# A query matrix half kept in SBUF, a gather ring of 17 slots instead of 25, and a new order of dots and weighted sums

## The chip, the cores and the metric

The kernel runs on one core of a Trainium2 chip. The metric is the device time of one execution in microseconds (us). Three runs of the kernel before took 2245.85, 2249.71 and 2253.37 us; the median is 2249.71 us. The profile is of one execution, which itself took 2249.71 us; its span from the first to the last instruction is 2247.4 us.

## The reference

One layer of a streaming encoder, over 512 prompt tokens with 16 learned meta tokens ahead of them and over 64 tokens of a second sequence with a cache of 512 rows. All is float32, width 1024.

```python
h = rms_norm(x, norm1_gain)
q, k, v, logf, hq, hk, hlogf, hi, hg = mixer_projections(h, w_in, ...)   # 1024 x 3080
att = fox_prompt(q, k, v, logf)              # 8 heads, attention with forget gates
o, S = hgrn_prompt(hq, hk, hlogf, hi)        # 4 heads, recurrence with a 128 x 128 state
x = x + concat(att, hgrn_output(o, hg)) @ w_out
h2 = rms_norm(x, norm2_gain)
# peer_ffn(h2): 8 heads, 16384 experts of one neuron each
q = (h2 @ w_query).reshape(T, 8, 2, 128)     # w_query: 1024 x 2048
s = einsum('thcd,hcnd->thcn', q, sub_keys)   # 128 keys per half
# the top 16 of each half, the 256 sums of pairs, the top 16 of these -> eidx, top_s
gate = softmax(top_s)
act = gelu(einsum('thkd,td->thk', expert_u[eidx], h2))
x = x + einsum('thk,thkd->td', gate * act, expert_v[eidx])
y = rms_norm(x, final_norm_gain)
```

For each token 128 rows of `expert_u` and 128 rows of `expert_v` are fetched by index, each row 4 KB. These rows are most of what the kernel moves.

## The kernel before

The tokens are worked in five tiles: tile 0 holds the 64 tokens of the second sequence and the 16 meta tokens, tiles 1 to 4 hold 128 prompt tokens each. The input projection of all tiles comes first. Then a loop over stages `t` = 0 to 4 runs attention and recurrence of tile `t`, `w_out`, the norm, the query projection, the scores against the keys, and the choice of experts (top-k, all on DVE). The last instruction of the choice, line 1569, writes the tile's indices to `idx_all`; the semaphore `chosen` then lets POOL fetch rows. The experts of tile `t-1` are worked off within stage `t`, and those of tile 4 after the last stage.

**Gathers.** POOL issues one indirect DMA per column of indices: 128 rows of 4 KB, one to each partition, 512 KB into one slot of a ring in SBUF (`ring`, 25 slots of 512 KB; lines 552 for u and 558 for v). A tile has 128 columns of u and 128 of v, tile 0 64 of each, since two groups of four heads lie side by side in its 128 partitions. Gather number i waits until slot i - 25 has been read (`slot_free`). No gather of a tile can be issued before that tile's `chosen`.

**Dots.** For each column of u, DVE multiplies the slot with h2 (held in the PSUM tensor PC) and sums (line 1323, `some_dots`). When all of a tile are done, ACT applies gelu (line 778), DVE multiplies with the gates (`weights`, line 1340), and ACT copies the result in strips (`strip_weights`, line 751).

**Weighted sums.** For each column of v, ACT writes a small diagonal matrix (line 758, `diagonals`, eight buffers), and PE multiplies it with the slot into the PSUM tensor PD (line 984, `weighted_quads`, always four columns together, a quad). PE frees the slots.

**The order** is written out by hand in three tables: `DOT_PLACES` says how many of 128 dots stand at which place of the next stage on DVE, `LEFT_PLACES` and `NEXT_PLACES` do the same for quads on PE and diagonals on ACT. The places, in order, are `start`, `head0` to `head7` (attention, after each head's scores), `levels`, `masks`, `gram1`, `gram2` (recurrence), `norm` (after its state update), `out` (DVE, during the `w_out` product), `rows` (after `w_out`), `pq0` and `pq1` (after each half of the query product), and `top` (during the choice). Each engine works in program order, so a dot or a quad whose row has not landed holds up what stands behind it. POOL issues gathers in the order of these tables. In the kernel before, 82 dots of a full tile stand at `start` to `gram2`, 14 at `out` and 32 at `rows`; 10 quads of tile t-1 stand at `top` of stage t, and the 22 left over stand at `start` to `gram2` of stage t+1.

**Weights.** `w_out` (8 blocks of 512 KB) and the query matrix (16 blocks) are streamed in every stage by SP's queue through a ring of five slots (`load_w_out`, `streamed`, line 1173). A block is asked for when the block five places ahead of it has been used.

## Time and profile before

| | |
|---|---|
| median of 3 runs | 2249.71 us |
| the profiled execution, its span | 2249.71 us, 2247.4 us |
| PE, DVE, ACT, POOL busy | 54%, 56%, 17%, 51% |
| moved by DMA | 738.82 MB, mean 329 GB/s |
| of it by POOL's queue (gathers, mostly) | 621.39 MB |
| of it by SP's queue | 116.43 MB |
| granted TensorE clock, mean | 0.737 |

The shares of busy time are means over parts that differ: the first 440 us hold the input projection and stage 0, and have no gathers; then come stages 1 to 4, which end with the choice of their tile; then the experts of tile 4. In the rows below an interval between two choices is one stage.

### The profile page before, as it was taken

To read this page: it belongs to the slowest core of one execution; us is meant where nothing else is said; L and a number is where in the kernel's file an instruction comes from. 1 tells how busy PE (TensorE), PEld (TensorE's weight loads), DVE (VectorE), ACT (ScalarE), POOL (GpSimd) and SP (SyncE) were. 2 spreads that over 40 slices of the span, in tenths; PEclk is the share of its full clock that TensorE was granted. 3 is DMA by queue.
4 is the path that set the end of the run, shared out by engine and by line. 5 is a ranking of instruction groups with operands and counts; after the bars stand their busy time and mean duration, and the time that the engine had idled before them with its cause. 6 is when DMAs were issued, how large, how long until landed. Compare 5 with 4: busy or idle time off the path is not lost.

```text
span 2247.4 us, 15720 instructions
## 1 busy us (share of the span) xinstructions
PE 1224.5 (54%) x4932; PEld 535.6 (24%) x4932; DVE 1260.8 (56%) x2795; ACT 371.6 (17%) x1034; POOL 1145.6 (51%) x1189
## 2 busy tenths in 40 slices
PE   4899976336771456734554673556567232223454
PEld 2544442124320133201123220122322000000110
DVE  3345131686597697874437787444878655565001
ACT  1222111021130111211112121111112100001211
POOL 3012100172327764537776453777645377777772
PEclk9799997655995677966657797577679555556887
DMA  9212317397959999979999996999999699999997
GB/s 334 85 57 77 130 45 244 109 408 283 362 186 352 409 398 403 410 273 409 409 409 397 412 410 258 409 409 409 407 411 410 252 410 409 409 410 409 411 409 303
DMA packets 208434, 738.82 MB, mean 329 GB/s; under 512 B 23664, under 2 KB 25952, under 8 KB 207200
## 3 DMA queue, kind: packets, MB, share of 16 engines
q0 software_dynamic: 170400, 621.39, 70.1%
q1 hardware_dynamic: 37952, 116.43, 13.9%
q8 instruction: 40, 0.66, 0.1%
q14 instruction: 42, 0.34, 0.0%
HBM read 721.49 MB, written 15.70 MB: 328 GB/s over the span
## 4 chain that ended last, share of the span: by engine, by line
DVE 24%; DMA 23%; PE 20%; POOL 15%; issue 6%; ACT 2%; DVEq 0%; POOLq 0%; ACTq 0%
DMA arena<-peer_expert_v,idx_v 10%; POOL arena L552 8%; DMA arena<-peer_expert_u,idx_all 7%; POOL arena L558 7%; PE PB L1173 5%; DVE arena L1323 5%; PE PD L904 4%; DMA lev<-peer_w_query 4%; PE PD L984 2%; DMA lev<-w_out 2%; DVE lev L1519 2%; DVE lev L1528 2%; DVE w L1456 1%; PE PA L1173 1%; PE PA L1124 1%
## 5 line engine op out<-in xcount | busy, mean ns | idle before, releaser
L552 POOL DMA_INDIRECT arena<-peer_expert_u,idx_all x576 | 544.1, 945 | 509.9 <-DVE idx_all L1569 222.2
L1323 DVE SCALAR_TENSOR_TENSOR arena<-arena,PC 128x1024 f32<-128x1024 f32 x576 | 675.9, 1218 | 162.9 <-DMA arena<-peer_expert_u,idx_all 156.2
L558 POOL DMA_INDIRECT arena<-peer_expert_v,idx_v x576 | 548.5, 952 | 269.4 <-issue 144.3
L984 PE MATMUL PD<-arena,diag_v 128*32 128x512 f32 x1792 | 371.1, 900 | 573.0 <-DMA arena<-peer_expert_v,idx_v 499.6
L984 PEld LDWEIGHTS PD<-arena,diag_v 128*32 128x32 f32 x1792 | 81.9, 142 | 818.6 <-issue 818.2
L758 ACT ACTIVATE diag_v<-consts,gate_all 128x32 f32<-128x32 f32 x576 | 135.6, 309 | 487.1 <-PE PD L984 363.9
L1173 PE MATMUL PB<-lev,rows_t 128*128 128x512 f32 (+1 forms) x320 | 171.6, 694 | 30.1 <-DMA lev<-w_out 14.0
L904 PE MATMUL PD<-arena 128*128 128x512 f32 x384 | 175.3, 612 | 0.0
L1388 DVE TENSOR_TENSOR PA<-PA,consts 128x128 f32<-128x128 f32 (+4 forms) x56 | 14.0, 250 | 258.7 <-PE PA L1042 258.4
L984 PE MATMUL PA<-arena,diag_v 128*32 128x512 f32 x512 | 86.1, 804 | 78.8 <-DMA arena<-peer_expert_v,idx_v 78.8
L1173 PEld LDWEIGHTS PB<-lev,rows_t 128*128 128x128 f32 (+1 forms) x320 | 66.7, 217 | 130.6 <-issue 80.2
L904 PEld LDWEIGHTS PD<-arena 128*128 128x128 f32 x384 | 73.3, 196 | 86.2 <-issue 85.3
L798 ACT ACTIVATE w<-PA,small 64x576 f32<-64x576 f32 (+5 forms) x48 | 25.3, 528 | 392.5 <-DVE small L1391 386.8
L1173 PE MATMUL PA<-lev,rows_t 128*128 128x512 f32 (+1 forms) x160 | 77.3, 612 | 18.5 <-DMA lev<-peer_w_query 18.5
L1583 DVE TENSOR_TENSOR lev<-lev,PD 128x1024 f32<-128x1024 f32 x1 | 1.2, 1222 | 127.6 <-PE PA L984 127.6
L1124 PE MATMUL PA<-lev 128*128 128x128 f32 x248 | 45.4, 355 | 30.5 <-DVE w L1456 30.4
L1061 PE MATMUL PB<-v_pr,w 128*128 128x64 f32 (+1 forms) x224 | 47.6, 351 | 24.7 <-ACT w L817 24.7
L1042 PE MATMUL PA<-k_pr,qa 128*16 128x16 f32 (+5 forms) x96 | 37.5, 490 | 41.9 <-issue 41.9
L984 PEld LDWEIGHTS PA<-arena,diag_v 128*32 128x32 f32 x512 | 19.4, 128 | 146.4 <-issue 146.4
L1061 PEld LDWEIGHTS PB<-v_pr,w 128*128 128x128 f32 (+1 forms) x224 | 39.4, 244 | 57.8 <-ACT w L817 29.5
L1124 PEld LDWEIGHTS PA<-lev 128*128 128x128 f32 x248 | 41.9, 261 | 40.9 <-DVE w L1456 21.4
L1323 DVE DVE_READ_ACCUMULATOR arena<-arena,PC 128x1 f32 x576 | 47.7, 83 | 0.0
(266 smaller groups left out, 1369.7 us busy)
## 6 DMA issues: line engine op xcount, KB each, us to landing
lev<-peer_w_query SPq DMA_DIRECT2D x80, 512.0 KB, 9.5
lev<-w_out SPq DMA_DIRECT2D x40, 512.0 KB, 9.5
arena<-w_in SPq DMA_DIRECT2D x8, 2048.0 KB, 14.4
arena<-peer_expert_u,idx_all POOLq DMA_INDIRECT x576, 10.7
arena<-peer_expert_v,idx_v POOLq DMA_INDIRECT x576, 17.9
arena<-w_in POOLq DMA_DIRECT2D x4, 2048.0 KB, 8.7
act<-staged SPq DMA_DIRECT2D x4, 1796.0 KB
staged<-arena POOLq DMA_DIRECT2D x7, 1024.0 KB, 4.8
```

The lines of the kernel that those rows point to most:

```text
L552: pool.indirect_dma_start(slot, None, peer_expert_u[0], bass.IndirectOffsetOnAxis(ap=idx_all[:, k:k + 1], axis=0)).then_inc(arrived, 16)
L558: pool.indirect_dma_start(slot, None, peer_expert_v[0], bass.IndirectOffsetOnAxis(ap=idx_v[:, k:k + 1], axis=0)).then_inc(arrived, 16)
L758: return eng.activation(diag_v[:, at * STRIP:(at + 1) * STRIP], consts[:, C_FOLD:C_FOLD + STRIP], ACT.Copy, scale=gate_all[:, k:k + 1])
L904: last = pe.matmul(out, x[:, c * P:(c + 1) * P], weights[:, c, :], start=(c == 0), stop=(c == DC - 1))
L984: ins = pe.matmul(psum[c * STRIP:(c + 1) * STRIP, half * 512:(half + 1) * 512], diag_v[:, at * STRIP:(at + 1) * STRIP], ring[v_place[n + i ...
L1042: last = pe.matmul(score_psum(a, n)[0:m, k0:k1], qa[:, h * P + q0:h * P + q0 + m], keys[:, h, k0:k1], start=True, stop=True)
L1061: last = pe.matmul(attended(t)[0:m, h * HD:(h + 1) * HD], w2[0:k, at:at + m], value_rows(t, q0, i, k, h // (HEADS // KV_HEADS)), start=(i ...
L1124: pe.matmul(psum[:, l * P:(l + 1) * P], both, both, start=True, stop=True)
L1173: last = pe.matmul(out[:, half * 512:(half + 1) * 512], rows_t[:, c % DC * P:c % DC * P + n], w_out_sb[:, slot, half * 512:(half + 1) * 51 ...
L1323: eng.scalar_tensor_tensor(out=slot, in0=slot, scalar=1.0, in1=h2_dots[:, :], op0=ALU.mult, op1=ALU.mult, accum_out=out).then_inc(free, 1)
L1519: eng.max_index(idx[:, i, 0:8], val[:, i, 0:8], values[i])
L1528: last = eng.max_index(idx[:, i, 8:16], val[:, i, 8:16], left[i])
```

## The change

Half of the query matrix stays in SBUF. The eight slots that hold it are taken from the ring of gathers, which goes from 25 slots to 17; the arena keeps its size of 25 slots. POOL loads the eight blocks once, in stage 0, after the stores that free this part of the arena. In each stage the first half of the query product reads them there, and SP streams 16 blocks instead of 24.

The second half of the query product goes to PC instead of PA. PC holds h2 for the dots of the previous tile, so all of these must be done before: the tables put all 128 dots at `start` to `gram2`, gelu comes before the recurrence's output, and `weights` at `norm`. Of a full tile's 32 quads, 20 stand in the stage in which its dots are done (2 at each of `norm`, `rows`, `pq0`, `pq1`, and 12 at `top`) and 12 are left over for the next stage. All 16 quads of tile 0 fit into stage 1.

```diff
-RING = 25
+RING = 17
-DOT_PLACES = [("start", 8)] + [(f"head{h}", 7) for h in range(HEADS)] + [
-    ("levels", 5), ("masks", 5), ("gram1", 4), ("gram2", 4), ("out", 14), ("rows", 32)]
+DOT_PLACES = [("start", 9)] + [(f"head{h}", 11) for h in range(HEADS)] + [
+    ("levels", 8), ("masks", 9), ("gram1", 7), ("gram2", 7)]
...
-NEXT_PLACES = [("top", 10)]
+NEXT_PLACES = [("norm", 2), ("rows", 2), ("pq0", 2), ("pq1", 2), ("top", 12)]
...
-        arena = sb("arena", [P, RING * D])
+        arena = sb("arena", [P, (RING + DC) * D])
...
+        w_query_sb = arena[:, DC * D:2 * DC * D].rearrange("p (c n) -> p c n", c=DC)
+
-        ring = [arena[:, n * D:(n + 1) * D] for n in [*range(2 * DC, RING), *range(2 * DC)]]
+        ring = [arena[:, n * D:(n + 1) * D] for n in [*range(2 * DC, DC + RING), *range(DC)]]
...
+            def load_w_query(c):
+                pool.dma_start(w_query_sb[:, c, :], peer_w_query[0, c * P:(c + 1) * P, 0:D]).then_inc(wq_in, 16)
...
+                if t:
+                    gelu(t - 1)
                 if t > 1:
...
+                if t == 0:
+                    pe.wait_ge(wq_in, 16 * DC)
                 nq = P if t else N_SAMPLE
                 pe.wait_ge(x1_ready, t + 1)
-                for c in range(DC, 2 * DC):
-                    streamed(c, PB[0:nq, :], nq)
+                for half in range(2):
+                    for c in range(DC):
+                        last = pe.matmul(PB[0:nq, half * 512:half * 512 + 512], rows_t[:, c * P:c * P + nq],
+                                         w_query_sb[:, c, half * 512:half * 512 + 512], start=(c == 0), stop=(c == DC - 1))
+                last.then_inc(pq_done, 1)
                 weighted_quads(PD, t, "pq0")
                 pe.wait_ge(ho_evac, t + 1)
-                for c in range(2 * DC, 3 * DC):
-                    streamed(c, PA[0:nq, :], nq)
+                if t:
+                    pe.wait_ge(u_free, columns_of(t - 1)[-1] + 1)
+                for c in range(DC, 2 * DC):
+                    last = streamed(c, PC[0:nq, :], nq)
                 weighted_quads(PD, t, "pq1")
...
                 item_sigmoids(t, "norm")
+                if t:
+                    eng.wait_ge(top_done, t)
+                    weights(t - 1)
...
-                some_dots(t, "out")
...
-                some_dots(t, "rows")
-                if t:
-                    eng.wait_ge(top_done, t)
-                    weights(t - 1)
```

Three places show the moves. First DVE in stage 3 before, from the last masks of the recurrence (L1454, L1456) to the square of its output (L1477):

```order
L1454 TENSOR_TENSOR w<-PA,level_masks 128x1024 [waits gram_done]
L1456 TENSOR_REDUCE w<-w 128x128 [waits dve_step]
L1468 SCALAR_TENSOR_TENSOR state<-state,small,PB 128x128 [waits st_done,ho_done,at_ready]
L1468 SCALAR_TENSOR_TENSOR state<-state,small,PB 128x128 x3
L1477 TENSOR_TENSOR w<-w 128x512 [waits mask_hgain_in,ho_evac]
```

and the same place now (L1471 is the mask, L1485 the state, L1357 `weights`, L1497 the square):

```order
L1471 TENSOR_TENSOR w<-PA,level_masks 128x1024 [waits gram_done]
L1473 TENSOR_REDUCE w<-w 128x128 [waits dve_step]
L1485 SCALAR_TENSOR_TENSOR state<-state,small,PB 128x128 [waits st_done,ho_done,at_ready]
L1485 SCALAR_TENSOR_TENSOR state<-state,small,PB 128x128 x3
L1357 TENSOR_TENSOR dots_all<-dots_all,gate_all 128x128 [waits gelu_done,top_done]
L1497 TENSOR_TENSOR w<-w 128x512 [waits mask_hgain_in,ho_evac]
```

`weights` has come in between the state and the norm; the dots that stood behind the norm are gone from there.

Second, ACT in stage 3 from the copy of the recurrence's output to the root of its norm, before:

```order
L857 ACTIVATE w<-PB 128x512 [waits ho_done]
L675 ACT_TABLE_LOAD
L675 ACTIVATE small<-small 128x4 [waits square_ready]
L676 ACT_TABLE_LOAD
L676 ACTIVATE small<-small 128x4 [waits act_step]
L863 ACTIVATE rows_t<-PA 128x1024 [waits mixt_done]
```

and now, with the strips (L760) and the diagonals (L767) between them:

```order
L868 ACTIVATE w<-PB 128x512 [waits ho_done]
L760 ACTIVATE gate_all<-dots_all 32x32 [waits wgt_done]
L760 ACTIVATE gate_all<-dots_all 32x32 x15
L767 ACTIVATE diag_v<-consts,gate_all 128x32 [waits v_free,act_step]
L767 ACTIVATE diag_v<-consts,gate_all 128x32 [waits v_free] x7
L684 ACT_TABLE_LOAD
L684 ACTIVATE small<-small 128x4 [waits square_ready]
L685 ACT_TABLE_LOAD
L685 ACTIVATE small<-small 128x4 [waits act_step]
L874 ACTIVATE rows_t<-PA 128x1024 [waits mixt_done]
```

The 16 strips, the 8 diagonals and the first table load now stand ahead of the root on ACT.

Third, PE in stage 3 around the first half of the query product. Before, it came right after the transposes of h2 (L1183), and each block waited for its load:

```order
L1173 MATMUL PB<-lev,rows_t 128x512
L1183 MATMUL PA<-consts,rows 128x128 [waits h2_ready]
L1183 MATMUL PA<-consts,rows 128x128 x7
L1173 MATMUL PB<-lev,rows_t 128x512 [waits wo_in3,x1_ready,h2t_evac]
L1173 MATMUL PB<-lev,rows_t 128x512
L1173 MATMUL PB<-lev,rows_t 128x512 [waits wo_in4]
```

Now two quads (L993) stand before the transposes (L1193) and two behind the product from SBUF (L1203):

```order
L993 MATMUL PD<-arena,diag_v 32x512 [waits row_in13,row_in12,vdiag_done,row_in11,row_in10]
L993 MATMUL PD<-arena,diag_v 32x512 x7
L993 MATMUL PD<-arena,diag_v 32x512 [waits row_in0,row_in16,vdiag_done,row_in15,row_in14]
L993 MATMUL PD<-arena,diag_v 32x512 x7
L1193 MATMUL PA<-consts,rows 128x128 [waits h2_ready]
L1193 MATMUL PA<-consts,rows 128x128 x7
L1203 MATMUL PB<-arena,rows_t 128x512 [waits x1_ready,h2t_evac]
L1203 MATMUL PB<-arena,rows_t 128x512 x15
L993 MATMUL PD<-arena,diag_v 32x512 [waits row_in4,row_in3,vdiag_done,row_in2,row_in1]
L993 MATMUL PD<-arena,diag_v 32x512 x7
```

The waits for blocks have left the first half, and quads with waits for rows and diagonals have come in around it.

## Rows read from the trace of the kernel before

**Rows 1.** Windows: stages 1 to 4, then tile 4's experts; columns named in the first line

```profile
core 0: us, PE busy (x) PEld busy (x) DVE busy (x) ACT busy (x) POOL busy (x), PEclk, DMA share, GB/s
440.22:677.73 237.51, 138.49 (x504) 75.90 (x504) 170.90 (x447) 42.24 (x105) 100.36 (x104) 0.72 0.79 302
677.73:988.13 310.40, 157.90 (x624) 73.36 (x624) 246.07 (x575) 52.80 (x146) 182.71 (x192) 0.74 0.96 381
988.13:1381.33 393.20, 205.61 (x904) 87.08 (x904) 248.67 (x575) 66.48 (x202) 242.79 (x256) 0.71 0.97 387
1381.33:1773.30 391.97, 213.61 (x932) 92.24 (x932) 250.20 (x583) 68.10 (x201) 242.93 (x256) 0.71 0.97 385
1773.30:2247.40 474.10, 164.73 (x864) 34.32 (x864) 178.53 (x291) 60.91 (x234) 323.84 (x344) 0.65 0.99 395
```

**Rows 2.** Line 1569, who waited for it: engine, tile, line, us, times

```profile
  POOL arena L552: 222.2, 5
```

**Rows 3.** Windows: ten us within the choice of tile 3, columns as rows 1

```profile
1370.00:1380.00 10.00, 2.08 (x16) 1.23 (x12) 9.69 (x15) 2.71 (x9) 0.00 (x0) 0.84 0.00 1
```

**Rows 4.** Timeline of PE, quads: start, us, engine, line, what, count [idle before <-releaser]

```profile
1033.58 3.64 PE L984 MATMUL PD<-arena,diag_v 128*32 128x512 f32 x16 [6.52 <-DMA arena<-peer_expert_v,idx_v]
1052.79 3.64 PE L984 MATMUL PD<-arena,diag_v 128*32 128x512 f32 x16 [6.70 <-DMA arena<-peer_expert_v,idx_v]
...
1169.10 3.55 PE L984 MATMUL PD<-arena,diag_v 128*32 128x512 f32 x16 [5.58 <-DMA arena<-peer_expert_v,idx_v]
...
2211.48 1.92 PE L984 MATMUL PA<-arena,diag_v 128*32 128x512 f32 x16 [1.72 <-DMA arena<-peer_expert_v,idx_v]
```

**Rows 5.** Timeline of DVE in stage 1

```profile
456.26 0.30 DVE L1388 TENSOR_TENSOR PA<-PA,consts 128x128 f32<-128x128 f32 x1
...
460.43 0.29 DVE L1388 TENSOR_TENSOR PA<-PA,consts 128x128 f32<-128x128 f32 x1
...
491.52 0.42 DVE L1422 TENSOR_TENSOR lev<-w 128x256 f32<-128x256 f32 x1 [4.26 <-ACT w L839]
```

**Rows 6.** Timeline of ACT in stages 1 and 2, the recurrence's exponentials

```profile
497.31 4.04 ACT L844 ACTIVATE lev<-lev 128x4608 f32<-128x4608 f32 x1 [5.83 <-DVE lev L1429]
...
801.69 4.04 ACT L844 ACTIVATE lev<-lev 128x4608 f32<-128x4608 f32 x1 [5.08 <-DVE lev L1429]
```

**Rows 7.** Timeline of DVE in stage 3

```profile
1208.00 1.22 DVE L1454 TENSOR_TENSOR w<-PA,level_masks 128x1024 f32<-128x1024 f32 x1 [3.37 <-PE PA L1125]
...
1218.37 1.22 DVE L1323 SCALAR_TENSOR_TENSOR arena<-arena,PC 128x1024 f32<-128x1024 f32 x1
...
1222.94 1.22 DVE L1454 TENSOR_TENSOR w<-PA,level_masks 128x1024 f32<-128x1024 f32 x1
...
1325.40 1.68 DVE L1516 MAX8 lev<-PB 128x8 f32<-128x128 f32 x8 [0.69 <-PE PA L1209]
```

**Rows 8.** Timeline of ACT in stage 3, strips and diagonals

```profile
1324.74 3.80 ACT L751 ACTIVATE gate_all<-dots_all 32x32 f32<-32x32 f32 x16 [0.43 <-DVE dots_all L1340]
1328.58 1.80 ACT L758 ACTIVATE diag_v<-consts,gate_all 128x32 f32<-128x32 f32 x8
```

**Rows 9.** Timeline of PE, stages 0, 1 and 3: products, transposes, quads of tile 0

```profile
348.73 16.22 PE L1173 MATMUL PB<-lev,rows_t 128*128 128x512 f32 x32 [1.11 <-ACT rows_t L863]
...
391.36 13.90 PE L1173 MATMUL PA<-lev,rows_t 128*64 128x512 f32 x32
...
624.11 34.53 PE L984 MATMUL PD<-arena,diag_v 128*32 128x512 f32 x160 [2.35 <-ACT diag_v L758]
...
1247.45 10.56 PE L1173 MATMUL PB<-lev,rows_t 128*128 128x512 f32 x20 [1.11 <-ACT rows_t L863]
1263.47 7.65 PE L1173 MATMUL PB<-lev,rows_t 128*128 128x512 f32 x12 [5.46 <-DMA lev<-w_out]
1277.72 1.97 PE L1183 MATMUL PA<-consts,rows 128*128 128x128 f32 x8 [6.61 <-DVE rows L1500]
1280.81 13.04 PE L1173 MATMUL PB<-lev,rows_t 128*128 128x512 f32 x24 [1.11 <-ACT rows_t L867]
...
1317.44 1.98 PE L1173 MATMUL PA<-lev,rows_t 128*128 128x512 f32 x4 [0.58 <-DMA lev<-peer_w_query]
```

More of the change, by code:

```diff
@@ L76 @@
 NEG = -1e30
-DOT_PLACES = [("start", 8)] + [(f"head{h}", 7) for h in range(HEADS)] + [
-    ("levels", 5), ("masks", 5), ("gram1", 4), ("gram2", 4), ("out", 14), ("rows", 32)]
-LEFT_PLACES = [("start", 2)] + [(f"head{h}", 2) for h in range(HEADS)] + [
-    ("levels", 1), ("masks", 1), ("gram1", 1), ("gram2", 1)]
-NEXT_PLACES = [("top", 10)]
+DOT_PLACES = [("start", 9)] + [(f"head{h}", 11) for h in range(HEADS)] + [
+    ("levels", 8), ("masks", 9), ("gram1", 7), ("gram2", 7)]
+LEFT_PLACES = [("start", 1)] + [(f"head{h}", 1) for h in range(HEADS)] + [
+    ("levels", 1), ("masks", 1), ("gram1", 1)]
+NEXT_PLACES = [("norm", 2), ("rows", 2), ("pq0", 2), ("pq1", 2), ("top", 12)]
 LATER = TILES - 1
@@ L345, in build @@
             n_next = sum(quads for _, quads in NEXT_PLACES) * QUAD
-            if t > 1:
-                first, left, quads_before = values_before(t - 2) + n_next, SLOTS - n_next, 0
-                of_tile = (values_before(t - 1) - first) // QUAD
+            if t > 2:
+                taken = values_before(t - 2) + n_next
                 for place, quads in LEFT_PLACES:
-                    taken = of_tile * quads_before * QUAD // left
-                    quads_before += quads
-                    values_at[t, place] = range(first + taken * QUAD, first + of_tile * quads_before * QUAD // left * QUAD)
-                assert values_at[t, place].stop == values_before(t - 1)
+                    values_at[t, place] = range(taken, taken + quads * QUAD)
+                    taken += quads * QUAD
+                assert taken == values_before(t - 1)
             taken, end = values_before(t - 1), values_before(t)
@@ L484, in load_w_out @@
                 def load_w_out(c):
-                    slot, first = c % WO_RING, (c // DC - 1) * D
-                    src = w_out[0] if c < DC else peer_w_query[0, :, first:first + D]
+                    slot, src = c % WO_RING, w_out[0] if c < DC else peer_w_query[0, :, D:2 * D]
                     sp.dma_start(w_out_sb[:, slot, :], src[c % DC * P:(c % DC + 1) * P, :]).then_inc(wo_in[slot], 16)
@@ L628, in _ @@
                 elif group == G_Q:
+                    pool.wait_ge(stored, 16 * (LATER_STORES - 2))
+                    pool.wait_ge(hq_stored, 16)
+                    for c in range(2, DC):
+                        load_w_query(c)
                     store(SQ, buf_f)
@@ L633, in _ @@
             pool.wait_ge(stored, 16 * LATER_STORES)
-            pool.wait_ge(hq_stored, 16)
+            for c in range(2):
+                load_w_query(c)
             pool.dma_start(v_pr[:, 1:TILES, :], staged.rearrange("t p n -> p t n")[:, :, SV:SV + KV_W]
@@ L1169, in streamed @@
                     slot = c % WO_RING
-                    per_tile = len(range(slot, 3 * DC, WO_RING))
+                    per_tile = len(range(slot, 2 * DC, WO_RING))
                     pe.wait_ge(wo_in[slot], 16 * (per_tile * t + c // WO_RING + 1))
@@ L1176, in streamed @@
                     last.then_inc(wo_used, 1)
+                    return last
                 for c in range(DC):
@@ L1202, in _ @@
                 pe.wait_ge(keys_in, 16 * (t + 1))
-                for n, psum in enumerate((PB, PA)):
+                for n, psum in enumerate((PA, PB)):
                     pe.wait_ge(qt_evac, 2 * t + n + 1)
@@ L1510, in _ @@
                 ph = top_heads(t)
-                scores = [(PB, PA)[i // PH][:, (i % PH) * NKEY:(i % PH + 1) * NKEY] for i in range(2 * ph)]
+                scores = [(PA, PB)[i // PH][:, (i % PH) * NKEY:(i % PH + 1) * NKEY] for i in range(2 * ph)]
                 def sixteen(values, left, val, idx, read=None):
```

30 lines of the change are left out of this document (14 added, 16 removed).

## The prediction

> **What bounds the kernel now.** I read the windows cut at the five writes of `idx_all` first. They show four stages of 237.5, 310.4, 393.2 and 392.0 us and a last part of 474.1 us for tile 4's experts [rows 1]. From stage 2 on the DMA share is 0.96 to 0.99 at 381 to 395 GB/s; in stage 1 it is 0.79. The reader is to see that DVE is never that full (170.9 of 237.5, 246 of 310, 249 of 393). The second view is who waits for line 1569: POOL does, 222 us in five waits, most of it ahead of the first choice, where there is nothing to gather yet [rows 2]. Third, a window within the choice of tile 3: DMA share 0.00, while DVE is busy 9.69 of 10 us [rows 3]. So two things alternate. In the front of a stage (`start` to `head7`) PE waits for rows of v: from quad to quad at the same place of two heads, 15 gathers, 19.21 us pass, 1.28 us a gather [rows 4]. From `levels` to the next choice a chain of DVE, PE and ACT runs that ends with the top-k, and dots and gathers lie beside it as far as their places allow. The choice can't start before that chain is through, and nothing of the next tile can be gathered before the choice.
>
> **The sum, by stage.** It is made against the profiled execution, 2249.7 us, which is also the median of the three runs; its span is 2247.4, and the 2.3 us around it stay. The working durations are: a gather 1.28 us; a dot 1.14 us (four between 1218.37 and 1222.94 [rows 7]); 8 diagonals 1.80, 16 strips 3.80 [rows 8], so 1.9 for tile 0's 8; a quad 1.92 to 3.64 [rows 4], and 3.45 for tile 0 (ten in 34.53 [rows 9]).
>
> *Bytes.* 8 blocks fewer in each of stages 1 to 4 are 32 x 1.28 = 41 us of DMA time. Where a chain decides, they are worth only the waits they caused. Loading the kept half in stage 0 falls before gathers exist; I put it at 0 (bounds 0 and +10, 8 blocks).
>
> *Front.* Stages 3 and 4: up to `head7` there were 136 gathers, now 133 (9 + 8 x 11 dots, 9 quads). They still set the pace, since DVE's 11 dots take 12.5 of the 19.2 us of a head: -3 x 1.28 = -3.8. The 136th row of stage 3 is used at 1169.10, 181.0 after the choice, so the n-th at 6.9 + 1.28 n. Stage 2: tile 0 has nothing left over, and 97 dots stand there instead of 64 and some quads. The 97th row is there at 131.1; with its dot, 0.9 for the attention's output and 5.8 for the level differences (491.52 to 497.31 [rows 5, 6]) the exponentials start at 138.9. They started at 801.69 - 677.73 = 124.0 [rows 6], so +14.9. Stage 1: a head is a mask and 3 dots, 4.17 us [rows 5], all DVE; with 5 dots 6.45, eight times +18.2. From the last head's mask (481.3 by that step) to 491.52 there are 10.2 us for 6.5 of DVE work, so the last head's 2.3 is hidden: +16.0.
>
> *`levels` to `gram2`.* 31 dots instead of 18, and DVE is the chain here: 13 x 1.14 = 14.8. The first gram's wait of 3.37 us [rows 7] swallows 3.4 in stages 3 and 4: +11.4. In stage 2 no quads delay the grams and I count all 14.8. Stage 1 has 20 dots (9 at `gram2`, where the remainder goes) instead of 8: 13.7, of which I let waits of that kind take 6: +7.8. Bounds for a stage: 0 (all in waits) and 14.8.
>
> *`norm`.* `weights` itself is 0.3. On ACT the strips and 8 diagonals now stand ahead of the root that DVE waits for: 3.8 + 1.8 = +5.6 (stage 1: 1.9 + 1.8 = +3.7). Gelu runs beside the last mask, 0. Bounds 0 and 7 (with its table loads).
>
> *`w_out`.* It took 23.7 us in stage 3 (1247.45 to 1271.12), 5.46 of it waiting for a block behind gathers; in stage 0, where DMA is free, 16.22 [rows 9]. Between `norm` and `rows` only 8 gathers can go out now, so the blocks come in time: -7.4 in stages 3 and 4, estimated -3.2 in stage 2 and -1.6 in stage 1 by their lower shares. Bounds 0 and -7.5.
>
> *`rows`.* Two quads stand between `w_out` and h2's transposes. Their diagonals come after the root, some 2 us before h2 is ready: +3.5 (bounds 0 and 7.3, two quads at 3.64). For tile 0, 2 x 3.45: +5.7.
>
> *Query product.* From the transposes (1277.72) to the first maximum (1325.40) 47.7 us [rows 7, 9]: 3.1 up to the product (1280.81), 38.6 for it (last block done 1319.42), 6.0 behind it. A half without waits is 13.90 to 16.22 [rows 9]; I take 29.6 for both. Behind each half now stand the copy of the result, four diagonals and two quads, about 2.2 + 2 x 1.92 = 6.0. Together 3.1 + 29.6 + 12.0 + 6.0 = 50.7, so +3.0 (bounds -3 and +13); with tile 0's quads +9.0.
>
> *The choice* is as long as before: 55.9 us (1325.40 to 1381.33). Of 48 v rows at `top`, 17 lie landed; the other 31 take 40 us, some 7 less than is left.
>
> | stage | front | levels to gram2 | norm | w_out | rows | query | sum |
> |---|---|---|---|---|---|---|---|
> | 1 | +16.0 | +7.8 | +3.7 | -1.6 | +5.7 | +9.0 | +40.6 |
> | 2 | +14.9 | +14.8 | +5.6 | -3.2 | +3.5 | +3.0 | +38.6 |
> | 3, 4, each | -3.8 | +11.4 | +5.6 | -7.4 | +3.5 | +3.0 | +12.3 |
>
> *Last part.* 344 gathers before, now 128 + 48 + 128 = 304, and here DMA is full from end to end (share 0.99 [rows 1]): -40 x 1.28 = -51.2. Seventeen slots are 21.8 us of transfers, longer than the way from the last dot to the first freed slot (gelu, strips, diagonals, a quad: about 10).
>
> Sum: 40.6 + 38.6 + 24.6 - 51.2 = +52.6, so **2302 us**. The check by bytes: stage 3 would last 405.5 us with 10 us less to move, so DMA idles some 45 us of it, between `norm` and `top`, where 17 slots stand full of rows whose quads come only one pair at a time.
>
> The Trainium skill (Perfetto Trace Analysis, Identifying the Most-Contended Engine) says to work on the engine with the highest utilization first, here DMA. By that rule the 41 us of bytes would come off; that is the first rival. The same page (Optimization Strategy) reads a gap that keeps coming back on the engine that should be full as a possible lack of room in SBUF for the next piece. The gap in rows 3 is not of that kind, as it waits for indices; after the change I expect one that is.
>
> **Rivals.**
> 1. *Bytes decide.* If the stages keep their idle DMA time (about 21 us in stage 3) and the moved dots vanish in waits, the time falls by 41 to about 2209. For it: shares of 0.96 to 0.99 [rows 1]. Against it: in the back of a stage DVE's dots at `out` and `rows`, 46 x 1.14 = 52 us, lay beside PE's products for nothing, and 13 of them now lie on the chain. Faster than before from the point where the four stages together grow by less than 51.
> 2. *The added terms come at half.* If waits take up the 13 dots (-11 a stage, 45 in all), the sum is about 2257; with a little more it is no change.
> 3. *The ring starves more than I say.* If the run at `top` holds up the end of the choice or ring refills come late in the front, 7 us a stage on top: about 2330.
> 4. The kept half not arriving in time in stage 0: at most +10, 2312, inside the forecast's range.
>
> **Chances.** Forecast 0.66 (own range 2275 to 2325), bytes 0.10, half terms 0.10, starving 0.14. The range that should hold 8 in 10 is 2262 to 2332. About 0.3% can be told from no change in a measurement of this kernel. Faster by more 0.10, within 0.04, slower 0.86.
>
> **What would show it.** Cut at the writes of `idx_all` again: stages of about 278, 349, 405 and 404 us, then 423. The DMA share of stages 3 and 4 falls to about 0.88, and of stage 2 more; the last part stays at 0.99. In stage 3 the last mask ends 7 to 8 us later after the choice than before; the root's wait at `norm` grows by 5 to 6; `w_out` has no wait for a block; two quads stand in front of h2's transposes. Wrong would be: stages 1 and 2 within 10 us of their old length (dots hidden), or a last part that doesn't shrink by about 50 (then 17 slots are too few there).

## The result, and the profile after

The changed kernel took a median of **2331.40 us** (2318.58 to 2331.51 in three runs) against 2249.71 before: ratio 1.0346, interval 1.03 to 1.0392. It is 3.5% slower. Forecast were 2302 us, within 2262 to 2332, and the median lies 0.6 us inside that range. The sign came out, and the loss lies in the four stages and the gain in the last part, as written down; but five terms of the sum were mis-sized, all of them towards too fast a kernel. The profiled execution grew by 78.1 us (2249.71 to 2327.78), not by 52.6, so 25.5 us have to be accounted for.

The windows of the changed kernel, cut at the writes of `idx_all` (its line 1584), columns as in [rows 1]:

```profile
core 0: us, PE busy (x) PEld busy (x) DVE busy (x) ACT busy (x) POOL busy (x), PEclk, DMA share, GB/s
437.17:719.65 282.48, 155.03 (x600) 76.97 (x600) 170.96 (x447) 45.54 (x128) 122.62 (x128) 0.75 0.74 284
719.65:1072.78 353.13, 155.81 (x676) 79.24 (x676) 248.88 (x575) 52.14 (x152) 201.03 (x208) 0.66 0.90 347
1072.78:1485.44 412.66, 197.34 (x920) 87.22 (x916) 247.28 (x575) 65.20 (x202) 244.56 (x256) 0.70 0.92 358
1485.44:1901.44 416.00, 200.03 (x932) 90.97 (x932) 249.58 (x584) 69.21 (x209) 244.52 (x256) 0.71 0.91 353
1901.44:2325.50 424.06, 128.58 (x704) 27.21 (x704) 178.49 (x291) 51.24 (x194) 286.63 (x304) 0.64 0.98 392
```

The stages grew by 45.0, 42.7, 19.5 and 24.0 us, the last part fell by 50.0. DVE's busy time is what it was, to 2 or 3 us, in every stage [rows 1]: the same work, in another place. Stages of 278, 349, 405 and 404 us were forecast; they took 282.5, 353.1, 412.7 and 416.0. The DMA share of stages 3 and 4 fell from 0.97 to 0.92 and 0.91, though the kernel moves less, and its mean rate with it (329 before):

```profile
DMA packets 203825, 722.03 MB, mean 310 GB/s; under 512 B 23152, under 2 KB 25440, under 8 KB 202592
```

The most telling view is stage 3 cut into sections: from its start to the exponentials (front), from there to the last mask, from the mask to the first maximum of the top-k, and the choice. Before:

```profile
988.13:1187.00 198.87, 93.33 (x432) 34.44 (x432) 91.96 (x177) 25.67 (x102) 149.86 (x160) 0.62 1.01 401
1187.00:1233.80 46.80, 22.37 (x128) 14.93 (x128) 39.19 (x61) 8.31 (x15) 29.95 (x32) 0.71 1.01 394
1233.80:1325.40 91.60, 63.51 (x172) 30.58 (x172) 62.65 (x118) 14.81 (x20) 47.61 (x51) 0.83 1.03 411
1325.40:1381.33 55.93, 26.40 (x172) 7.14 (x172) 54.88 (x222) 17.68 (x66) 15.36 (x15) 0.84 0.72 290
```

After:

```profile
1072.78:1269.60 196.82, 68.31 (x304) 31.02 (x300) 128.53 (x243) 20.80 (x76) 140.77 (x150) 0.60 1.01 400
1269.60:1326.90 57.30, 19.85 (x113) 14.17 (x113) 53.72 (x87) 8.76 (x13) 39.87 (x42) 0.67 0.93 353
1326.90:1429.40 102.50, 77.56 (x304) 34.04 (x308) 10.04 (x24) 24.76 (x71) 29.83 (x33) 0.85 0.75 278
1429.40:1485.44 56.04, 31.62 (x204) 7.99 (x204) 54.98 (x222) 10.88 (x43) 34.09 (x33) 0.82 0.92 366
```

Read the third row of each. DVE's 62.65 busy us beside the products of PE are 10.04 now; PE's 63.51 are 77.56; and DMA, at 1.03 there before, is at 0.75. The dots have gone into the second section, where DVE is the chain (39.19 of 46.80 busy, now 53.72 of 57.30), and the quads have come into the third, where PE is the chain. The choice is as long as before, with more gathers beside it.

### The profile page after: what moved, and what is told of

It is laid out like the page before. It is cut to its first block, busy times and chain, and to the rows that moved or that the text cites. A ratio compares the mean times of both kernels' runs of the same rounds, so it can differ in the third digit from the quotient of the medians.

```text
span 2325.5 us, 15684 instructions
## 1 busy us (share of the span) xinstructions
PE 1178.6 (51%) x4932; PEld 533.8 (23%) x4932; DVE 1261.6 (54%) x2795; ACT 364.3 (16%) x1030; POOL 1156.6 (50%) x1197
## 4 chain that ended last, share of the span: by engine, by line
DVE 28%; PE 24%; DMA 22%; POOL 9%; issue 4%; ACT 4%; DVEq 0%; POOLq 0%; ACTq 0%
DMA arena<-peer_expert_v,idx_v 13%; DVE arena L1340 10%; POOL arena L551 6%; PE PD L993 6%; DMA arena<-peer_expert_u,idx_all 5%; PE PD L913 4%; PE PB L1203 3%; POOL arena L557 3%; PE PB L1182 2%; PE PC L1182 2%; DMA lev<-w_out 2%; DMA lev<-peer_w_query 2%; DVE lev L1534 1%; DVE lev L1543 1%; DVE w L1473 1%
## 5 line engine op out<-in xcount | busy, mean ns | idle before, releaser
L557 POOL DMA_INDIRECT arena<-peer_expert_v,idx_v x576 | 556.9, 967 | 482.5 <-PE PD L993 287.4
L993 PE MATMUL PD<-arena,diag_v 128*32 128x512 f32 x1792 | 346.0, 852 | 598.8 <-DMA arena<-peer_expert_v,idx_v 530.0
L993 PEld LDWEIGHTS PD<-arena,diag_v 128*32 128x32 f32 x1792 | 80.4, 140 | 823.6 <-issue 823.1
L767 ACT ACTIVATE diag_v<-consts,gate_all 128x32 f32<-128x32 f32 x576 | 135.5, 309 | 463.6 <-PE PD L993 339.0
L1531 DVE MAX8 lev<-PA 128x8 f32<-128x128 f32 x40 | 8.4, 281 | 280.6 <-PE PB L1226 241.8
L993 PE MATMUL PA<-arena,diag_v 128*32 128x512 f32 x512 | 85.4, 797 | 80.8 <-DMA arena<-peer_expert_v,idx_v 80.8
L1070 PE MATMUL PB<-v_pr,w 128*128 128x64 f32 (+1 forms) x224 | 55.4, 396 | 112.5 <-ACT w L826 112.5
L1182 PE MATMUL PB<-lev,rows_t 128*128 128x512 f32 x160 | 77.6, 638 | 16.3 <-DMA lev<-w_out 10.7
L1070 PEld LDWEIGHTS PB<-v_pr,w 128*128 128x128 f32 (+1 forms) x224 | 46.3, 283 | 145.9 <-ACT w L826 119.7
L1182 PE MATMUL PC<-lev,rows_t 128*128 128x512 f32 (+1 forms) x160 | 73.1, 603 | 8.5 <-DMA lev<-peer_w_query 8.5
L1203 PE MATMUL PB<-arena,rows_t 128*128 128x512 f32 (+1 forms) x160 | 72.7, 614 | 5.6 <-ACT rows_t L878 5.6
L1514 DVE TENSOR_TENSOR w<-w,PB 128x1024 f32<-128x1024 f32 (+1 forms) x5 | 6.1, 1220 | 103.3 <-PE PB L1182 103.3
```

Of the source, the lines that this page charges most:

```text
L557: pool.indirect_dma_start(slot, None, peer_expert_v[0], bass.IndirectOffsetOnAxis(ap=idx_v[:, k:k + 1], axis=0)).then_inc(arrived, 16)
L767: return eng.activation(diag_v[:, at * STRIP:(at + 1) * STRIP], consts[:, C_FOLD:C_FOLD + STRIP], ACT.Copy, scale=gate_all[:, k:k + 1])
L993: ins = pe.matmul(psum[c * STRIP:(c + 1) * STRIP, half * 512:(half + 1) * 512], diag_v[:, at * STRIP:(at + 1) * STRIP], ring[v_place[n + i ...
L1070: last = pe.matmul(attended(t)[0:m, h * HD:(h + 1) * HD], w2[0:k, at:at + m], value_rows(t, q0, i, k, h // (HEADS // KV_HEADS)), start=(i ...
L1182: last = pe.matmul(out[:, half * 512:(half + 1) * 512], rows_t[:, c % DC * P:c % DC * P + n], w_out_sb[:, slot, half * 512:(half + 1) * 51 ...
L1203: last = pe.matmul(PB[0:nq, half * 512:half * 512 + 512], rows_t[:, c * P:c * P + nq], w_query_sb[:, c, half * 512:half * 512 + 512], star ...
```

## The experiments

All ratios are to the kernel before. Its median beside them was 2250.82 us for the first three and the kept half with 14 quads, 2248.76 for the 13 dots, the kernel without quads between, the kernel before with 14 quads and the kept half with 16, and 2249.72 or 2249.4 for the rest. A "section" is a stretch of one stage as above.

**The ring of 17 slots alone.** Everything else as before; the arena has the same size.

```diff
-RING = 25
+RING = 17
```

> The kernel before with a ring of 17 slots and nothing else; all work is done. Theory A (the time was lost because dots, strips and quads now lie on the chain of a stage; the smaller ring costs little): 2255 to 2270 us, stages within 5 us of before, the last part unchanged at 474. Theory B (the ring of 17 starves the gathers): most of the 80 us is here already, 2300 or more, with stages 3 and 4 some 10 us longer each and a last part that grows too.

2251.16 us, ratio 1.0009 (0.9993 to 1.0025), some 4 us less than even theory A had. The stages are 237.9, 309.8, 393.6, 393.1 and 475.3 us, each within 1.2 us of [rows 1]. The ring's size costs nothing here, so the forecast's third rival has its time nearly right (2330) by a mechanism that isn't there.

**The new order alone.** The tables, the places of gelu and `weights`, and PC for the second half, with a ring of 25 and the whole query matrix streamed (the diff is against the changed kernel).

```diff
-RING = 17
+RING = 25
...
-                for half in range(2):
-                    for c in range(DC):
-                        last = pe.matmul(PB[0:nq, half * 512:half * 512 + 512], rows_t[:, c * P:c * P + nq],
-                                         w_query_sb[:, c, half * 512:half * 512 + 512], start=(c == 0), stop=(c == DC - 1))
+                for c in range(DC, 2 * DC):
+                    streamed(c, PB[0:nq, :], nq)
```

> The new order of dots and quads with the query product's second half in PC, but a ring of 25 slots and all of the query matrix streamed as before; all work is done. Theory A: the added terms all stay and the waits for blocks come back in the query product, so at least as slow as the full change, 2320 to 2350 us. Theory B: with 25 slots the starving is gone, about 2260.

2334.76 us, ratio 1.039 (1.0358 to 1.0423), stages 284.4, 352.9, 413.5, 413.4 and 424.2. Theory A's range holds. That is the changed kernel's time to 3 us by the medians (to 10 by the ratios, whose intervals overlap), with 16.8 MB more to move. So the order is the whole loss, and within it no gain of the kept half with its shorter ring can be told from nothing. By sections it saves 3.0 us of stage 3's query section (57.2 to 54.2) and loses 1.9 in the front (194.8 to 196.8); in stage 4 both are against it, by 0.3 and 1.0.

The prediction expected that lack of room, 17 slots full of rows, would keep DMA waiting between `norm` and `top`. The third section of stage 3 with 25 slots, to be set beside the third row of the changed kernel above:

```profile
1327.54:1432.87 105.33, 78.69 (x304) 33.77 (x308) 10.07 (x26) 24.76 (x71) 30.48 (x33) 0.87 0.86 327
```

POOL issues 33 gathers in it with either ring. The higher DMA share (0.86 for 0.75) is some 14 us of transfers, of which the 8 blocks streamed again are about 10 by estimate, at 1.28 us each. Eight more slots do not close that gap.

**The kept half and the ring in the old order.** Tables, places and the second half's PSUM (PA) as before. Against the changed kernel:

```diff
-NEXT_PLACES = [("norm", 2), ("rows", 2), ("pq0", 2), ("pq1", 2), ("top", 12)]
+NEXT_PLACES = [("top", 10)]
...
-                    last = streamed(c, PC[0:nq, :], nq)
+                    last = streamed(c, PA[0:nq, :], nq)
```

> The kernel before with half of the query matrix in SBUF and a ring of 17, but the old order of dots and quads and the old PSUM tensors; all work is done. Theory A: 41 us of bytes come off stages 1 to 4 where DMA sets the pace, the waits for blocks in the query product go (about 6 us a stage, part of the same gain), the small ring takes back up to 20: 2205 to 2235 us. Theory B: as slow as ring_17 alone less the bytes, 2265 or more.

2222.43 us, ratio 0.989 (0.9859 to 0.9921), inside theory A's range. Stages 1 to 4 take 228.6, 303.2, 385.3 and 385.8: 8.9, 7.2, 7.9 and 6.1 us less. The gain lies at the query product, which takes 41.2 us from h2's transposes to the first maximum in stage 3 instead of 47.7; its first half has no waits for blocks now and the second two short ones, of which the first is shown (PE; start, us, engine, line, what, count, idle before and releaser):

```profile
1261.32 16.44 PE L1205 MATMUL PB<-arena,rows_t 128*128 128x512 f32 x32 [1.11 <-ACT rows_t L878]
1277.59 10.78 PE L1184 MATMUL PA<-lev,rows_t 128*128 128x512 f32 x24
1288.96 1.98 PE L1184 MATMUL PA<-lev,rows_t 128*128 128x512 f32 x4 [0.59 <-DMA lev<-peer_w_query]
```

The saved 32 blocks, with the shorter ring, are thus worth 28 us of their 41 here by the medians (25 by the ratio), and 3 to 10, which is not clear of nothing, in the new order.

**The 13 dots moved onto the chain, and nothing else.** The kernel of the experiment before, with 13 of the 32 dots at `rows` moved up.

```diff
-    ("levels", 5), ("masks", 5), ("gram1", 4), ("gram2", 4), ("out", 14), ("rows", 32)]
+    ("levels", 8), ("masks", 9), ("gram1", 7), ("gram2", 7), ("out", 14), ("rows", 19)]
```

> The kernel resident_old_order (2222 us) with one change: 13 of the 32 dots at `rows` stand at `levels`, `masks`, `gram1` and `gram2` instead (8, 9, 7, 7 as in the new order); all work is done. Theory A (these 13 dots are added to the chain of DVE that the recurrence hangs on): +2 in stage 1, +15 in stage 2, +11 in stages 3 and 4, 2252 to 2262 us. Rival C (DMA sets the pace of the whole stage, and dots beside it are hidden wherever they stand): within 10 us of 2222.

2262.69 us, ratio 1.006 (1.0043 to 1.0077), so 40 us more than without the move, 0.7 us above theory A's range and far from rival C. Stages 2 to 4 grew by 16.2, 11.0 and 13.5 us, stage 1 by 0.4. In stage 3 the section from the exponentials to the last mask went from 44.8 to 57.6 us. The window of its stage 3 shows DVE as busy as before, and the share down from 0.97 to 0.95:

```profile
985.56:1381.82 396.26, 201.06 (x904) 84.17 (x904) 249.09 (x576) 66.45 (x202) 242.05 (x256) 0.71 0.95 373
```

This is the term "levels to gram2" of the sum, measured by itself.

**The changed kernel without quads between `norm` and `pq1`.** All its dots stay where the change put them; 14 quads stand at `top` and 18 are left over.

```diff
-LEFT_PLACES = [("start", 1)] + [(f"head{h}", 1) for h in range(HEADS)] + [
-    ("levels", 1), ("masks", 1), ("gram1", 1)]
-NEXT_PLACES = [("norm", 2), ("rows", 2), ("pq0", 2), ("pq1", 2), ("top", 12)]
+LEFT_PLACES = [("start", 1)] + [(f"head{h}", 2) for h in range(HEADS)] + [
+    ("levels", 1)]
+NEXT_PLACES = [("top", 14)]
```

> The full change with its quads at `norm`, `rows`, `pq0` and `pq1` taken away from there: 14 at the choice, 18 left over for the next stage; the dots stay early; all work is done. Theory A: the parts between the last mask and the choice shrink to their length in the kernel before, 34 us less in stage 1 and 25 less in each of the others; the 24 more gathers in the fronts of stages 3 and 4 and in the last part give back 31 each, and 8 in stage 2 give back 10: about 2325, by stages 248, 338, 419, 422 and 455. Theory B (without quads between, nothing frees the 17 slots for 100 us, and gathers are what is missing): 2370 or more, with a choice or a next front that waits for rows of v.

2351.42 us, ratio 1.0455 (1.0438 to 1.0473); the stages 251.0, 337.9, 430.1, 430.1 and 461.1. The sections behave as theory A has it: in stage 3 `norm` takes 10.8 us instead of 16.2, `w_out` with `rows` 26.4 instead of 32.2, the query section 38.2 instead of 54.1, 27 us in all. DVE's wait for the root is back at its old length, and both halves of the product run through:

```profile
1332.15 0.16 DVE L1258 TENSOR_TENSOR small<-small 128x4 f32<-128x4 f32 x1 [1.79 <-ACT small L687]
```

```profile
1364.66 15.48 PE L1205 MATMUL PB<-arena,rows_t 128*128 128x512 f32 x32 [1.11 <-ACT rows_t L880]
1379.97 13.90 PE L1184 MATMUL PC<-lev,rows_t 128*128 128x512 f32 x32
```

But the total missed theory A by 26 us. The front of stages 3 and 4 has 8 quads more, 32 gathers, which are 41 us at 1.28; it grew by 43.2 in stage 3. By stage the expectation missed 3, 0, 11, 8 and 6 us (248, 338, 419, 422 and 455 expected): the first two stages are right, and the fronts of 3 and 4 and the last part, where the moved quads' gathers went, are not. Taking quads off the chain is no gain when they go where every gather costs its full time: they have to go into the standstill at the choice.

**Filling the standstill.** [rows 3] shows DMA at 0.00 within the choice of the kernel before. The old order has 10 quads at `top`; the next runs put more there and leave fewer over. With the kept half, 14:

```diff
-NEXT_PLACES = [("top", 10)]
+NEXT_PLACES = [("top", 14)]
...
-    ("levels", 1), ("masks", 1), ("gram1", 1), ("gram2", 1)]
+    ("levels", 1)]
```

(`start` gives one of its two up as well.)

> The kernel resident_old_order with 14 instead of 10 quads at the choice (18 instead of 22 left over for the next stage); all work is done. Theory A: DMA stood still for about 21 us at each choice because nothing more could be gathered before the new indices; 16 more gathers fit there. Stages 2 to 4 and the last part lose up to 20 us each, at most 80 in all, against resident_old_order, and the choice itself keeps its 55.9 us: 2140 to 2180. Theory B: the 17 slots can't feed 56 gathers within the choice, the next stage's start is held up and the gain is under 20 us.

2188.05 us, ratio 0.9726 (0.969 to 0.9761); stages 228.9, 292.8, 382.8, 382.7 and a last part of 462.5. Neither theory has it: the gain of 34 us is more than theory B's 20, and the time 8 us above theory A's range. Stage 2 and the last part fell by 10 and 12 us, stages 3 and 4 by only 2 and 3. The same table in the kernel before, everything streamed and 25 slots:

> The kernel before (all weights streamed, ring of 25, old order) with 14 instead of 10 quads at the choice and 18 left over; all work is done. If the gain of resident_top14 over resident_old_order (34 us) is DMA time that stood still at the choice, it is there without the kept half too: 2205 to 2225. If it needs the time that the kept half has freed, 2235 or more.

2187.95 us, ratio 0.9728 (0.9712 to 0.9745), a gain of 61 us and so more than expected. Its stage 3 as a whole, and the choice in it, leave DMA no gap:

```profile
970.58:1349.10 378.52, 203.10 (x904) 88.09 (x904) 248.26 (x575) 66.14 (x201) 247.59 (x256) 0.72 1.01 401
...
1292.98:1349.10 56.12, 30.44 (x193) 7.07 (x192) 55.03 (x222) 15.68 (x68) 35.30 (x31) 0.82 1.02 410
```

With 14 quads the kept half brings nothing, although it takes away 41 us of transfers. Its query section in stage 3 is shorter (40.7 us against 47.6), its front longer (204.5 against 193.8). Other numbers of quads were tried with it, 16, 13 and 12; the diff is that of the 13 against the 14:

```diff
-    ("levels", 1)]
-NEXT_PLACES = [("top", 14)]
+    ("levels", 1), ("gram1", 1)]
+NEXT_PLACES = [("top", 13)]
```

> The kernel resident_top14 (2188 us) with 16 quads at the choice and 16 left over; all work is done. 64 gathers, 17 of them landed when the choice begins, need 47 x 1.28 = 60 us plus a copy of 1.8 MB, more than the 55.9 us of the choice, so the start of the next stage waits some 10 us, and gives it back with 8 fewer gathers of 1.28: within 8 us of 2188.

2202.22 us, ratio 0.979 (0.9774 to 0.9806); by the ratios that is 14 us above the run with 14 quads, and outside what was expected.

> resident_old_order (2222 us) with 13 quads at the choice and 19 left over; all work is done. In resident_top14 the first head of stages 3 and 4 came some 4 us later after the choice than in resident_old_order, since 56 - 17 = 39 gathers of 1.28 us, a copy of 1.8 MB (4.5 us) and some 5 us to start are 60, more than the 55.9 us of the choice. With 52 - 17 = 35 they are 55: no delay, and 12 gathers (15.4 us) come off each of stages 2, 3, 4 and the last part: 2160 to 2180. If the delay is no matter of the count: 2188 to 2195.

**2181.74 us, ratio 0.9699 (0.9685 to 0.9712)**, stages 231.1, 293.5, 373.1, 378.1, 463.2: the fastest of all, a little above the range expected.

> resident_old_order with 12 quads at the choice and 20 left over; all work is done. 48 - 17 = 31 gathers fit with 6 us to spare; 8 gathers (10.2 us) come off each of stages 2, 3, 4 and the last part: about 2181, 2175 to 2190.

2184.80 us, ratio 0.971 (0.9695 to 0.9725), as expected.

Why 14 are too many with the kept half is to be seen on PE after the choice. Quads placed at `top` come ahead of the next stage's head 0 in PE's program. With 14 of them the last runs at 974.93, 14.5 us after the choice at 960.42, and the transposes that head 0 needs come after it:

```profile
974.93 1.92 PE L995 MATMUL PD<-arena,diag_v 128*32 128x512 f32 x16 [1.68 <-DMA arena<-peer_expert_v,idx_v]
976.78 1.06 PE L1012 MATMUL PA<-consts,act 128*64 128x128 f32 x8
```

With 13 it runs at 969.37, 6.9 us after the choice at 962.43:

```profile
969.37 3.23 PE L994 MATMUL PD<-arena,diag_v 128*32 128x512 f32 x16 [3.19 <-DMA arena<-peer_expert_v,idx_v]
```

The first head's mask of stage 3 comes 34.2 us after the choice with 14 quads, 27.2 with 13. Here the ring's size does count. When the choice begins, a full ring of rows waits for its quads, and only the rest has to be fetched during it: with 14 quads 56 rows, less 25 slots 31, less 17 slots 39. With 25 slots POOL issues all 31 within the choice, as the row above has it; with 17 slots it issues 36 of the 39 there, and the rest come behind it:

```profile
1286.50:1343.26 56.76, 31.97 (x177) 6.85 (x176) 55.65 (x222) 14.44 (x62) 39.40 (x36) 0.71 1.03 411
```

In every run with 12 quads or more at `top` the first head's mask of stage 3 goes by that number: 25.1 for 27 rows (13 quads with 25 slots), 26.4 for 31 (14 quads with 25 slots, 12 with 17), 27.2 for 35 (13 with 17), 34.2 and 33.5 for 39 (14 with 17, 16 with 25), 38.2 for 47 (16 with 17). The runs with 10 quads don't fit: they have 15 rows with 25 slots and 23 with 17, and the mask comes at 31.2 and 30.5, with one quad more ahead of it at `start`. At 1.28 us a row 39 are 50 us of a choice of 56, at whose start the strips and the first diagonals are not yet there. The sections of stage 3 with 13 quads, cut as above, show the standstill gone (1.02 in the last row, where the kept half with 10 quads has 0.82 and the kernel before 0.72), and the gap that is left, in the second row, where the chain of the recurrence decides:

```profile
962.43:1157.20 194.77, 94.31 (x460) 34.93 (x460) 91.77 (x177) 30.99 (x115) 141.16 (x150) 0.66 1.03 409
1157.20:1200.40 43.20, 18.68 (x96) 15.75 (x96) 38.94 (x61) 6.50 (x7) 24.54 (x26) 0.65 0.76 277
1200.40:1278.90 78.50, 59.41 (x172) 30.09 (x172) 62.65 (x116) 14.79 (x20) 43.02 (x46) 0.83 1.03 411
1278.90:1335.55 56.65, 28.73 (x169) 6.55 (x173) 55.58 (x223) 14.40 (x62) 39.49 (x37) 0.83 1.02 410
```

The kernel before with 16 and 13 quads, by the same edits of the two tables:

> The kernel before with 16 quads at the choice and 16 left over; all work is done. before_top14 (2188 us) already has a DMA share of 1.01 in stages 2 to 4, so nothing stands still that two more quads could fill: 2175 to 2190, not the 2147 that 8 gathers fewer in each of four parts would give.

2195.88 us, ratio 0.976 (0.9745 to 0.9775), 7 us above the run with 14 by the ratios, and outside what was expected.

> The kernel before with 13 quads at top and 19 left over. It asks what the kept half is worth beside the filled standstill; the same table with the kept half took 2181.7 us. Theory A: with everything streamed the stages are already full of transfers at 14 quads (share 1.01), so one quad more or less at top only shifts four gathers between neighbours; 2184 to 2194 us, ratio about 0.973 to 0.975, stages 2 to 4 about 294, 379, 379. The kept half is then worth some 6 us. Theory B: 14 quads delay the next stage's first head here as they did with the kept half, and 13 give 5 to 6 us back: 2180 to 2184, and the kept half is worth nothing measurable in this table.

2198.45 us, ratio 0.978 (0.9766 to 0.9794), outside both ranges. With 27 rows to fetch its first head isn't late (25.1 us in stage 3). Stages 2 to 4 take 299.9, 380.3 and 378.4, the last part 460.2: the loss against 14 quads is 5.6 us in stage 2, 1.8 in stage 3 and 4.3 in the last part. So the kept half is worth 17 us at 13 quads, nothing at 14, and 6 between the best of each (2181.74 and 2187.95; the intervals of their ratios, 0.9685 to 0.9712 and 0.9712 to 0.9745, just meet). Whether another table would suit the streamed kernel better is open.

## Why the forecast had the sign right and the size wrong

The same milestones in both traces give the sum's terms as measured, each beside its forecast (us). `front` ends where the recurrence's exponentials start on ACT, `levels to gram2` where the last mask starts on DVE, `norm` with the start of the transposes ahead of `w_out`, `w_out` with its last matmul, `rows` with the start of h2's transposes, `query` with the first maximum:

| stage | front | levels to gram2 | norm | w_out | rows | query |
|---|---|---|---|---|---|---|
| 1 | +16.2 / +16.0 | +7.8 / +7.8 | +6.3 / +3.7 | -2.1 / -1.6 | +8.5 / +5.7 | +8.4 / +9.0 |
| 2 | +13.7 / +14.9 | +14.6 / +14.8 | +5.6 / +5.6 | -2.3 / -3.2 | +4.4 / +3.5 | +6.6 / +3.0 |
| 3 | -2.2 / -3.8 | +10.5 / +11.4 | +5.6 / +5.6 | -5.9 / -7.4 | +4.8 / +3.5 | +6.5 / +3.0 |
| 4 | +1.3 / -3.8 | +11.0 / +11.4 | +5.6 / +5.6 | -5.4 / -7.4 | +4.9 / +3.5 | +6.5 / +3.0 |

The choice was as long as before (55.9 to 56.0), and the last part -50.0 for -51.2. Summed over the stages, the misses are: query +10.0, rows +6.4, front +5.7, `w_out` +3.9, norm +2.7, levels to gram2 -1.5; with +0.3 of the choice, +1.2 of the last part and -3.05 of stage 0 that is the 25.5 us to 0.2. Nearly all of them go one way, and the range still held, by 0.6 us: that much of it was luck.

**Front, stages 1 and 2: right.** DVE paces stage 1 and rows of u pace stage 2, as worked out.

**Levels to gram2: right.** The seven dots behind the last gram stand one after another ahead of the mask on DVE; the first, the mask, and DVE's wait in the norm that follows:

```profile
1315.72 1.22 DVE L1340 SCALAR_TENSOR_TENSOR arena<-arena,PC 128x1024 f32<-128x1024 f32 x1
...
1323.72 1.22 DVE L1471 TENSOR_TENSOR w<-PA,level_masks 128x1024 f32<-128x1024 f32 x1
...
1340.04 0.16 DVE L1256 TENSOR_TENSOR small<-small 128x4 f32<-128x4 f32 x1 [7.21 <-ACT small L685]
```

**Norm: right for full tiles.** The last of these rows is DVE's wait for the root, 7.21 us. Before it was 1.79 (L1239):

```profile
1241.37 0.16 DVE L1239 TENSOR_TENSOR small<-small 128x4 f32<-128x4 f32 x1 [1.79 <-ACT small L676]
```

The 5.4 us between them are the strips and diagonals on ACT, 3.80 and 1.80 as in [rows 8], ahead of the root's two table loads and functions:

```profile
1331.33 3.80 ACT L760 ACTIVATE gate_all<-dots_all 32x32 f32<-32x32 f32 x16 [2.58 <-DVE dots_all L1357]
1335.17 1.80 ACT L767 ACTIVATE diag_v<-consts,gate_all 128x32 f32<-128x32 f32 x8
1336.99 1.28 ACT L684 ACT_TABLE_LOAD   x1
```

For tile 0, in stage 1, the forecast had a quad at 3.45 us from ten in a row [rows 9] and none of it in this section. Two took 9.37 there and stood ahead of the next transposes:

```profile
563.86 9.37 PE L993 MATMUL PD<-arena,diag_v 128*32 128x512 f32 x32 [4.53 <-ACT diag_v L767]
573.16 1.10 PE L1171 MATMUL PA<-consts,rows 128*128 128x128 f32 x8
```

This is where stage 1 missed +2.6 at norm and +2.8 at rows. The ten quads in a row had run at a granted clock of 1.00, the pair at 0.75 (first row before, second row after; columns as in [rows 1]):

```profile
624.11:658.64 34.53, 34.53 (x161) 11.46 (x162) 34.14 (x182) 10.53 (x37) 15.56 (x15) 1.00 0.73 274
563.86:573.23 9.37, 9.37 (x33) 2.46 (x34) 2.73 (x7) 3.68 (x8) 3.33 (x3) 0.75 0.56 196
```

**Query product: mis-sized, the largest miss.** The step "two quads behind each half, 2.2 + 2 x 1.92 = 6.0" should have been 7.4, twice, and the second half was not free of waits. PE in stage 3:

```profile
1377.46 14.00 PE L1203 MATMUL PB<-arena,rows_t 128*128 128x512 f32 x32 [1.11 <-ACT rows_t L878]
1393.50 5.34 PE L993 MATMUL PD<-arena,diag_v 128*32 128x512 f32 x32 [2.05 <-ACT diag_v L767]
1398.77 8.85 PE L1182 MATMUL PC<-lev,rows_t 128*128 128x512 f32 x20
1408.42 1.98 PE L1182 MATMUL PC<-lev,rows_t 128*128 128x512 f32 x4 [0.80 <-DMA lev<-peer_w_query]
...
1413.97 1.98 PE L1182 MATMUL PC<-lev,rows_t 128*128 128x512 f32 x4 [0.60 <-DMA lev<-peer_w_query]
1418.00 5.34 PE L993 MATMUL PD<-arena,diag_v 128*32 128x512 f32 x32 [2.04 <-ACT diag_v L767]
```

Two quads are 5.34 us, not 3.84. The difference goes with TensorE's granted clock, which the prediction did not look at. The 1.92 of [rows 4] was a quad at the higher level, 2.4 GHz (1.00), and the 3.64 one at the lower, 1.2 GHz (0.50), in the kernel before:

```profile
2211.48:2213.40 1.92, 1.92 (x16) 0.47 (x16) 0.00 (x0) 0.01 (x1) 0.00 (x0) 1.00 1.03 410
1033.58:1037.22 3.64, 3.64 (x17) 0.72 (x17) 0.00 (x0) 0.00 (x0) 2.73 (x4) 0.50 1.02 407
```

The pair in the changed kernel ran at 0.68, with 3.4 us of it at 0.50:

```profile
1393.50:1398.84 5.34, 5.34 (x33) 1.63 (x33) 0.00 (x0) 0.70 (x4) 1.90 (x3) 0.68 0.14 28
1394.57:1397.98 3.41, 3.41 (x20) 1.08 (x16) 0.00 (x0) 0.00 (x0) 1.35 (x2) 0.50 0.02 2
```

Before the clock fell PE had run the first half of the product, waited 2.05 us for the diagonals, and begun the pair. That the wait is what lowered it was not tested. Behind the wait of 2.05 that makes 7.4 each time, 2.8 us more in all. The halves themselves took 31.2 us for 29.6, as the three waits of the second (0.80, 0.98 and 0.60) add 2.4; the transposes ahead of them were 0.9 shorter, at a granted clock of 1.00 where it had been 0.50. Together +3.5, which is what the section missed. The run without these quads confirms it from the other side: the section falls by 15.9 us, 14.8 of which are the two pairs with their waits.

**Rows: the same price.** The pair between `w_out` and h2's transposes took 5.96 us in stage 3 and 6.15 in stage 4 (granted clock 0.60 in stage 3), where 2 x 1.92 were counted; some 0.9 of the difference lay ahead of the moment at which h2 was ready.

**`w_out`: mis-sized.** -7.4 takes for granted that no wait for a block is left, and "the blocks come in time" did not hold: a wait of 2.69 us in stage 3 and 3.19 in stage 4 remains. Without the transposes ahead of it, which were 0.9 us shorter by their higher clock, the product fell by 1.3, 1.4, 5.0 and 4.5 us. The row of stage 4:

```profile
1772.84 7.11 PE L1182 MATMUL PB<-lev,rows_t 128*128 128x512 f32 x12 [3.19 <-DMA lev<-w_out]
```

**Front of stage 4.** It grew by 1.3 where -3.8 was forecast. The gathers did what was forecast: the last head's quad came 177.4 us after the choice, where it had come after 181.0. From there to the exponentials it took 21.5 us, 4.9 more than before. Between the last head and the level differences PE's granted clock lay at 0.50, its lower level of 1.2 GHz, in this window:

```profile
1662.84:1684.40 21.56, 16.96 (x73) 10.04 (x73) 8.27 (x23) 3.16 (x9) 8.20 (x9) 0.50 0.92 367
```

The same ten matmuls of the attention's output took 2.58 us there and 1.47 before, at a granted clock of 1.00:

```profile
1662.84 3.64 PE L993 MATMUL PD<-arena,diag_v 128*32 128x512 f32 x16 [12.38 <-DMA arena<-peer_expert_v,idx_v]
1666.41 2.58 PE L1070 MATMUL PB<-v_pr,w 16*128 16x64 f32 x10
```

```profile
1565.45 1.47 PE L1061 MATMUL PB<-v_pr,w 16*128 16x64 f32 x10
```

In the new order PE has half the quads in the front (68.31 us busy in stage 3 instead of 93.33) and had waited 12.38 us for a row of v ahead of this place. Whether that is why the clock was low was not tested. From the end of that quad to the end of the last transposes ahead of the level differences PE took 10.6 us, and 6.1 before: 4.4 of the 5.1 us that this term missed. The quad itself adds 0.4.

**The rivals.** "Bytes decide" (2209) falls: the new order with all bytes takes as long as with the kept half. Their 41 us were worth 28 in the old order and 3 (not clear of nothing) in the new one, since in both a chain beside DMA sets part of the time. The Trainium skill (Perfetto Trace Analysis, Identifying the Most-Contended Engine) has the engine of highest utilization optimized first. Read as in the prediction, that all 41 would come off, it does not agree with these runs. "Half terms" (2257) falls too: the 13 dots cost 14.6, 10.5 and 11.0 us in stages 2 to 4, and in the experiment by themselves 14.9, 12.7 and 12.9. "The ring starves" falls as the cause of 7 us a stage: 17 slots cost nothing in the old order, and in the new one the fronts of stages 3 and 4 are at most 2.0 us shorter with 25. Its time of 2330 is nearer to the measured 2331.40 than the forecast's 2302, by luck: another cause made it. The kept half's load in stage 0 cost nothing: that part ended at 437.17, where the kernels without the load ended it between 437.7 and 440.2.

**Where the whole goes.** Against the kept half in the old order (2222.4 us) the change costs 109 us, and the sections of all stages, from the profiled executions, give: dots between the exponentials and the last mask 49.5, quads and waits in the query section 55.4, dots in the fronts of stages 1 and 2 29.7 (-2.5 in 3 and 4), strips and diagonals at `norm` 23.1, `w_out` with rows 6.5; the last part and stage 0 give back 51.5. That sums to 110.2, and the spans differ by 109.8.
